# Branch ends, norms and next entries of a two-layer FP32 backbone, split into two halves of 320 tokens

## The diff under test

The last two down units of a feed-forward branch are taken together by a new `exit`: both units' products for tokens 0 to 319, then both units' for tokens 320 to 639. The output projection of the mixing goes in the same two halves. The norms on VectorE and ScalarE (`border`) run once per half. The sums over partitions stand between the products of TensorE's program (`sum_odd` for y, `sum_even`, block by block, for x). The next branch begins with a new `entry` (or `mix_entry`): its first two units by half. In the mixing the first two input units, in eight pieces, now come before the gates, and the order of their loads and splits follows. The result is stored in two halves. `LAST` is the sixth border.

```diff
+                    def entry(g, n):
+                        base, w = [claim(n), None], [up_weights(n), up_weights(n + 1)]
+                        for k in range(KT):
+                            pe.wait_ge(h_ready, HR(g, 0, k))
+                            for b in range(2):
+                                up_part(base[0], w[0], b, 0, k)
+                        sum_odd(g, 1)
+                        base[1] = claim(n + 1)
+                        for b in range(2):
+                            for k in range(KT):
+                                up_part(base[1], w[1], b, 0, k)
+                                if 6 <= b * KT + k < 6 + KT:
+                                    sum_even(g, 1, b * KT + k - 6)
+                        for k in range(KT):
+                            pe.wait_ge(h_ready, HR(g, 1, k))
+                            for b in range(2):
+                                last = up_part(base[0], w[0], b, 1, k)
+                        last.then_inc(sig.unit_done, 1)
+                        for b in range(2):
+                            for k in range(KT):
+                                last = up_part(base[1], w[1], b, 1, k)
+                        last.then_inc(sig.unit_done, 1)
+
+                    def exit(g):
+                        n = DOWNS(g) + KT - 2
+                        base = [claim(n), claim(n + 1)]
...
+                        for u in range(2):
+                            for k in range(GF_T):
+                                last = part(u, 0, k)
+                            last.then_inc(half_done, 1)
+                        for k in range(GF_T):
+                            last = part(0, 1, k)
+                            if k == 4:
+                                sum_odd(g, 0)
+                        last.then_inc(sig.unit_done, 1)
+                        for k in range(GF_T):
+                            last = part(1, 1, k)
+                            if k == GF_T - 1:
+                                last.then_inc(sig.unit_done, 1)
+                            if g < LAST and k < KT:
+                                sum_even(g, 0, k)
+                        if g == LAST:
+                            sum_odd(g, 1)
...
                     ffn(0, 0)
-                    sums(1, U_GATES)
-                    sums(2, U_GATES)
+                    exit(3 * l)
+                    mix_entry(3 * l)
                     gates()
-                    dense(11)
+                    dense(3)
...
+                    def mix_entry(g):
+                        pe.wait_ge(sig.split_done, SD(l, U_C))
+                        for k in range(KT):
+                            pe.wait_ge(h_ready, HR(g, 0, k))
+                            for p in range(2):
+                                feat(p, k)
+                        sum_odd(g, 1)
+                        pe.wait_ge(sig.split_done, SD(l, U_C + 1))
+                        for p in (2, 3):
+                            pe.wait_ge(sig.dense_act, N_ACT[p - 2])
+                            for k in range(KT):
+                                feat(p, k)
+                                if 6 <= (p - 2) * KT + k < 6 + KT:
+                                    sum_even(g, 1, (p - 2) * KT + k - 6)
+                        pe.wait_ge(sig.dense_act, N_ACT[3])
+                        for k in range(KT):
+                            pe.wait_ge(h_ready, HR(g, 1, k))
+                            for p in (4, 5):
+                                feat(p, k)
...
+                    def norm_out(g, a):
+                        cols = COLS[a]
+                        dve.wait_ge(rstd_ready, SS(g, a, 0))
                         for k in range(KT + 1):
                             if k < KT:
-                                dve.wait_ge(sig.y_scaled, KT * s + k + 1)
-                                V.tensor_tensor(yT[:, k, :], yT[:, k, :], rstd[:, :], ALU.mult).then_inc(sig.y_norm, 1)
+                                dve.wait_ge(y_scaled, SC(g, k, a))
+                                V.tensor_tensor(yT[:, k, cols], yT[:, k, cols], rstd[:, cols], ALU.mult)\
+                                    .then_inc(y_norm, 1)
...
+                for a in range(2):
+                    sp.wait_ge(x_ready, XR(LAST, a, KT - 1))
+                    sp.dma_start(O["y"][:, :, COLS[a]], xT[:, :, COLS[a]]).then_inc(y_out, 16)
+                sp.wait_ge(y_out, 32)
...
-                sp.dma_start(O["y"], xT).then_inc(y_out, 16)
-                sp.wait_ge(y_out, 16)
```

More of the change, by code:

```diff
@@ L57 @@
 GRP_U = GF_T + KT
-U_GATES = MOD_U + 2 * GRP_U
-U_C = U_GATES + 1
-U_A = U_C + 4
+U_C = MOD_U + 2 * GRP_U
+U_GATES = U_C + 2
+U_V = U_GATES + 1
+U_A = U_V + 2
 U_D = U_A + 4
@@ L67 @@
 FIRST_U = [0] + [MOD_U] * (DEPTH - 1)
-N_PIECE_UNITS = U_O2 + 1 - U_C
+N_PIECE_UNITS = U_O2 - U_C
+W_IN = [U_C, U_C + 1] + list(range(U_V, U_O1))
 SPLIT = list(range(MOD_U, U_ALL))
@@ L98 @@
 PRE = [[("pre", 2 * z + f, a) for f in range(2) for a in range(2)] for z in range(2)]
-PIECES = []
-for _u, _parts in ((U_C, FEAT), (U_C + 1, FEAT), (U_C + 2, TOK), (U_C + 3, TOK),
+PIECES = [(U_C + _u, "feat", _m, _a) for _a in range(2) for _u in range(2) for _m in range(2)]
+for _u, _parts in ((U_V, TOK), (U_V + 1, TOK),
                    (U_A, TOK), (U_A + 1, FEAT), (None, PRE[0]), (U_A + 2, FEAT), (U_A + 3, TOK),
@@ L348, in build @@
         gate_cols = once("gate_cols")
+        mrow_ready, mtr_done = once("mrow_ready"), once("mtr_done")
+        half_done = once("half_done")
+        y_sum = once("y_sum")
+        sq_ready, acc_add = once("sq_ready"), once("acc_add")
+        y_scaled, y_norm = once("y_scaled"), once("y_norm")
+        x_ready, x_sq = once("x_ready"), once("x_sq")
+        ss_done, rstd_ready = once("ss_done"), once("rstd_ready")
+        hmul_ready, h_upper, h_ready = once("hmul_ready"), once("h_upper"), once("h_ready")
         signals = [Signals(once, l) for l in range(DEPTH)]
-        whole = lambda n: n if n <= U_GATES else n - N_PIECE_UNITS
+        whole = lambda n: n if n < U_C else U_C if n == U_GATES else n - N_PIECE_UNITS
         UD = lambda n: whole(n) + 1 + SLOTS
@@ L489, in _ @@
                         if s == 0:
+                            for q in range(2):
+                                load(W_IN[q], SLOT_W, I["w_in"][l, q])
                             load(U_GATES, KT * 96, I["w_gates"][l])
-                            for q in range(15):
-                                load(U_C + q, SLOT_W, I["w_in"][l, q])
+                            for q in range(2, 15):
+                                load(W_IN[q], SLOT_W, I["w_in"][l, q])
                             for q in range(4):
@@ L542, in _ @@
                         if s == 0:
+                            for q in range(2):
+                                split(W_IN[q], SLOT_W)
                             split(U_GATES, KT * 96)
-                            for q in range(15):
-                                split(U_C + q, SLOT_W)
+                            for q in range(2, 15):
+                                split(W_IN[q], SLOT_W)
                             for q in range(4):
@@ L587, in mod_turn @@
                             last = mm(ps[:, c:c + 2], mrow[:, m * P:(m + 1) * P], C("pick"), start=True, stop=True)
[L588 to L607, removed]
@@ new lines, in mod_turn, with sum_front, sum_odd @@
+                        last.then_inc(mtr_done, 1)
+                    def sum_front():
+                        pe.wait_ge(acc_add, KT)
+                        for a in range(2):
+                            last = mm(ps[:, (2 + a) * BANK:(2 + a) * BANK + HALF], ones, rstd[:, COLS[a]],
+                                      start=True, stop=True)
+                        last.then_inc(ss_done, 1)
+                        pe.wait_ge(rstd_ready, 1)
+                    def sum_odd(g, a):
+                        pe.wait_ge(acc_add, SQ(g, KT - 1, a))
+                        if a and g < LAST:
+                            pe.wait_ge(rstd_ready, SS(g, 0, 1))
+                        mm(ps[:, (2 + a) * BANK:(2 + a) * BANK + HALF], ones, rstd[:, COLS[a]],
+                           start=True, stop=True).then_inc(ss_done, 1)
@@ L609, in feature_major, with sum_even @@
+                    def sum_even(g, a, k):
+                        b = (1 if a else 3) * BANK
+                        pe.wait_ge(x_sq, XR(g, a, k))
+                        last = mm(ps[:, b:b + HALF], ones, yT[:, k, COLS[a]], start=k == 0, stop=k == KT - 1)
+                        if k == KT - 1:
+                            last.then_inc(ss_done, 1)
                     def feature_major(base, w, x, cols=P, need=None):
@@ L647, in down, with up_part @@
                         feature_major(base, w, a2, need=need).then_inc(sig.unit_done, 1)
+                    def up_part(base, w, b, a, k):
+                        c = base + (2 * b + a) * BANK
+                        return three_pass(ps[:, c:c + HALF], (w[b][:, 0, k, :], w[b][:, 1, k, :]),
```

(253 more changed lines are left out.)

154 lines of the change are left out of this document (61 added, 93 removed).

## The program it belongs to

```python
def half_ffn(x, j, s):
    h = modulate(rmsnorm(x, g[2 * s]), mod[:, 3 * s], mod[:, 3 * s + 1])
    y = swiglu(h, p['ffn_w1'][l, j], p['ffn_w3'][l, j], p['ffn_w2'][l, j])
    return x + 0.5 * mod[:, 3 * s + 2][:, None] * rmsnorm(y, g[2 * s + 1])

x = half_ffn(x, 0, 0)
h = modulate(rmsnorm(x, g[2]), mod[:, 3], mod[:, 4])
y, new = token_mixing(h, p, l, ctx)
x = x + mod[:, 5][:, None] * rmsnorm(y, g[3])
x = half_ffn(x, 1, 2)
```

## The kernel as it stood

| what | before |
|---|---|
| median of 3 runs (lowest to highest) | 3085.62 us (3082.04 to 3087.03) |
| the profiled execution, and its span | 3083.82 us, 3082.0 us |
| TensorE matmul busy | 2858.8 us (93%) |
| VectorE busy | 1431.4 us (46%) |
| ScalarE busy | 576.8 us (19%) |
| GpSimd busy | 1529.6 us (50%) |
| mean granted TensorE clock | 0.958 |

### One profiled run, no edit

The page is one execution under the profiler, slowest core; times in us unless marked ns, Lnnn a source line. Parts: engine busy times, 40 slices in busy tenths (PEclk is TensorE's granted clock), DMA queues, the critical chain, the costliest instruction groups (busy, mean ns, idle before and its releaser), DMA issues.

```text
span 3082.0 us, 48688 instructions
## 1 busy us (share of the span) xinstructions
PE 2858.8 (93%) x19812; PEld 2754.5 (89%) x19812; DVE 1431.4 (46%) x1998; ACT 576.8 (19%) x972; POOL 1529.6 (50%) x1556
## 2 busy tenths in 40 slices
PE   6999999898888799999989999989988897999996
PEld 3999999798888699999979999979887787999996
DVE  4672672624646577211167627544456555110212
ACT  2100012312213520001131001131222244100111
POOL 2677676333222357655547766635332232555653
PEclk6999999899899899999989999989999898999998
DMA  7333342211102233321224324322011211122221
GB/s 283 126 135 128 130 144 100 92 48 44 45 28 97 84 105 137 105 82 61 83 75 157 134 105 156 110 80 107 32 46 45 84 54 42 68 70 87 68 67 56
DMA packets 55874, 285.25 MB, mean 93 GB/s; under 512 B 6144, under 2 KB 12160, under 8 KB 37312
## 3 DMA queue, kind: packets, MB, share of 16 engines
q1 hardware_dynamic: 48528, 262.84, 24.6%
q10 hardware_dynamic: 7216, 20.60, 1.8%
HBM read 273.45 MB, written 9.97 MB: 92 GB/s over the span
## 4 chain that ended last, share of the span: by engine, by line
PE 86%; DVE 6%; ACT 2%; issue 2%; DMA 1%; POOL 1%; DVEq 1%; ACTq 0%; SPq 0%; POOLq 0%
PE ps L566 26%; PE ps L567 25%; PE ps L568 25%; PE ps L769 1%; PE ps L598 1%; ACT arena L984 1%; PE ps L712 1%; PE ps L732 1%; DMA first_raw<-in_w_mod 1%; PE ps L752 1%; DVE arena L1423 1%; PE ps L776 1%; POOL wsplit L524 1%; PE ps L747 1%; PE ps L895 1%
## 5 line engine op out<-in xcount | busy, mean ns | idle before, releaser
L519 POOL TENSOR_SCALAR wsplit<-raw 128x512 fp32r<-128x512 f32 (+2 forms) x776 | 460.6, 622 | 1511.3 <-issue 876.5
L566 PE MATMUL ps<-h,wsplit 128*128 128x320 f32 (+1 forms) x3488 | 1095.7, 314 | 40.4 <-DVE h L1406 29.6
L567 PE MATMUL ps<-h,wsplit 128*128 128x320 f32 (+1 forms) x3488 | 1086.1, 311 | 0.0
L568 PE MATMUL ps<-h,wsplit 128*128 128x320 f32 (+1 forms) x3488 | 1085.7, 311 | 0.0
L524 POOL TENSOR_TENSOR wsplit<-raw,wsplit 128x512 fp32r<-128x512 f32 (+2 forms) x776 | 1076.0, 1418 | 0.0
L566 PEld LDWEIGHTS ps<-h,wsplit 128*128 128x128 f32 (+1 forms) x3488 | 661.5, 190 | 53.3 <-issue 27.4
L567 PEld LDWEIGHTS ps<-h,wsplit 128*128 128x128 f32 (+1 forms) x3488 | 662.1, 190 | 0.0
L568 PEld LDWEIGHTS ps<-h,wsplit 128*128 128x128 f32 (+1 forms) x3488 | 661.3, 190 | 0.0
L566 PE MATMUL ps<-hidden,wsplit 128*128 128x320 f32 x1408 | 435.4, 309 | 2.0 <-POOL wsplit L524 2.0
L567 PE MATMUL ps<-hidden,wsplit 128*128 128x320 f32 x1408 | 435.1, 309 | 0.0
L568 PE MATMUL ps<-hidden,wsplit 128*128 128x320 f32 x1408 | 435.1, 309 | 0.0
(11 more groups left out here) (176 smaller groups left out, 2537.2 us busy)
## 6 DMA issues: line engine op xcount, KB each, us to landing
raw<-in_w SPq DMA_DIRECT2D x88, 1024.0 KB, 5.3
raw<-in_w SPq DMA_DIRECT2D x64, 704.0 KB, 4.1
arena<-in_w_cols SPq DMA_DIRECT2D x60, 512.0 KB, 3.6
tile_b<-in_w_cols SPq DMA_DIRECT2D x60, 512.0 KB, 3.6
raw<-in_w_in SPq DMA_DIRECT2D x30, 1024.0 KB, 4.9
first_raw<-in_w_mod SPq DMA_DIRECT2D x12, 1024.0 KB, 5.0
raw<-in_w_out SPq DMA_DIRECT2D x8, 768.0 KB, 4.4
spill<-xT ACTq DMA_DIRECT2D x2, 2560.0 KB, 8.8
```

The source lines that it names most:

```text
L519: nc.gpsimd.tensor_scalar(w[:, 0, at], src[:, at], 1.0, 1.0, ALU.mult, ALU.mult)\
L566: mm(out, w[0], x[0], start=first, stop=False)
L567: mm(out, w[0], x[1], start=False, stop=False)
L568: return mm(out, w[1], x[0], start=False, stop=last)
```

## A guess before measuring

TensorE was taken to set the time, with 181 us lost at six branch ends; 155 would remain, so 26 less, minus 6 for semaphores and a slower clock: 3065 us, range 3042 to 3086.

## Timing with the edit

Slower: a run takes 1.6% more time than it did.

The changed kernel takes 3131.47 us (median; 3128.5 to 3135.36) against 3085.11 us: ratio 1.0156, 95% interval 1.0143 to 1.0168. It is 46 us slower, where 20 us less were forecast.

What follows compares the result with a forecast made beforehand.

Steps and rivals of the forecast that it cites:

- TensorE stands still only at the borders, about 181 us in six places: Before the change, TensorE idles or crawls only where branches end: about 2 x 33, 3 x 29 and 28 us.
- The exit claims both last units, 6 us at each of four exits: With two slots for split weights, the last unit's 5.7 us split starts only after the unit before the pair: 6 us.
- Some 18 of 29 us remain at a border, 21 into the mixing: After halving: sum matmuls 11 us, idle first h's, VectorE's pace 3 us; into the mixing also bank waits and gate chain.
- After the mixing squares and scales pace the halves, and 25 us remain: At the two borders after the output projection, squares and scales set the halves' pace; 25 us remain at each.
- At the end 24 of 28 us remain, the exit's 6 us among them: Of the 28 us tail after the last product, 24 us remain, including the exit's 6 us split wait.
- The strongest way to the other side: Half-sized operations cost three quarters of whole ones: each half norm grows 3 us, ten times; about 3096 us; slower given 0.09.

## Looking back

### Why the prediction was wrong

The change made the kernel 46 us slower, 3131 us, where 3065 us were forecast. Three costs came with the halves, and the largest, the main cause, is a collision: at the first exit the norm of half 0 now begins 15 us after TensorE takes up the last two units of the branch, instead of 27 us, while GpSimd's splits of the next branch's first two units come 17 and 33 us after that moment, instead of 10 and 19. So they run just while VectorE does the norm of half 0 and its first steps to h. VectorE then starts an operation of 320 tokens every 1.48 us instead of every 0.40. With those splits cut down to 16 columns a piece the changed kernel took 3092 us, 39 us less; the same cut in the kernel before gave 7 us.

- **TensorE stands still only at the borders, about 181 us in six places.** Not quite: it also waits some 75 us inside the two mixings and 25 us for its first loads, but these are the same before and after. The change shows at the borders, as forecast. In the two profiled runs, 52 us apart, the five inner borders take 9, 10, 13, 14 and 6 us longer and the end 1 us less, where the forecast had each of the six 4 to 5 us shorter.
- **The exit claims both last units, 6 us at each of four exits.** Right in mechanism and nearly in size: 6.4 us each. With the second unit claimed only when its turn came, 25 us went: 18.6 us of waits, and most of the rest is the slow products behind the long waits. At the first exit TensorE stood still for 6.4 us, and from 520.4 to 523.5 us its granted clock was 0.50, the lower level of 1.2 GHz.
- **Some 18 of 29 us remain at a border, 21 into the mixing.** This step failed, and it is the largest miss. It priced half a norm at half a whole one, about 6 us, as its counter-case shows, in which three quarters would add 3 us. Undisturbed the price holds: at the last border, where no split follows, the 16 operations of half 0 (y times the root, plus x) take 6.5 us. At the three inner feed-forward exits they took 12.5 us (535.9 to 548.3 us at the first), and the first steps to h were stretched by another 5 us. The price was taken from the kernel before, where the splits were nearly over when its norm began. When GpSimd would now run was not worked out, though the forecast followed the same two slots for the exit's own wait.
- **After the mixing squares and scales pace the halves, and 25 us remain.** This failed too, by some 9 us at each of two borders. Squares and scales are ScalarE's work, and that alone takes 1.65 us a step. But there was one buffer for the square: ScalarE couldn't write the next until VectorE had added the last, VectorE came to that addition only after h's lower part, and this waited for ScalarE's upper part, which ScalarE did after the square. Six of a half's eight steps took 2.95 us; with two buffers by turns it was 1.65 us, and the kernel took 3113 us, 18 us less.
- **At the end 24 of 28 us remain, the exit's 6 us among them.** Right for the tail after the last product, which fell from 28 to 18 us. The exit's wait of 6.4 us and the slow products behind it took most of that back.
- **What the halves themselves are worth.** Without the exits' waits the forecast would have been 3041 us (3065 less 4 x 6). With all three obstacles taken away, a late claim, thin splits and two square buffers, the kernel took 3044 us. Thin splits give 7 us in the kernel before as well, so about 3051 us is the figure to compare, 10 us over the forecast. The two terms that were missing, the collision (32 us, without those 7) and the ring (18 us), make 50 of the 66 us between forecast and result. Where the other 16 us come from was not tested; some 5 us of them are what the three edits gave together beyond their sum.
- **The strongest way to the other side was the wrong one.** It had half-sized operations at three quarters of the whole ones' cost. Undisturbed they start every 0.40 us, whole ones every 0.74 us, which is little more than half. At the feed-forward exits VectorE lost its time to GpSimd, not to the size of its operations.

The trace names the collision: VectorE's operations with both inputs in SBUF were long exactly while GpSimd split, and the addition with one input from PSUM was not (0.47 us within the second split). The Trainium skill, page "SBUF — State Buffer", section "Who interferes with whom", states the rule: a VectorE instruction with two SBUF inputs contends with a GpSimd instruction that reads SBUF, and the one that issues second is blocked until the first is over. This case's trace agrees: 1.48 us from one VectorE operation to the next, beside GpSimd operations of 1.48 us each.

### What to carry to other kernels

When a change moves a stretch of work in time, work out what every other engine will do in that stretch, and whether one of them shares anything with the engine that now holds the critical path; here the norm came sooner and the splits later, and they met. Prices read from a trace in which the two did not meet don't hold. Where VectorE takes turns with GpSimd, a cut into halves means twice as many operations, each of which may wait for a turn; no run here varied the size of the operations under a split, so how much of the loss that makes isn't shown. And two engines that hand each other one buffer form a ring: add up its whole round, not the work of the busier engine. A second buffer of 320 columns was worth 18 us here.

### What the runs showed of the hardware

An operation of VectorE on 320 columns with both inputs in SBUF started every 0.40 us alone, every 0.82 us beside GpSimd's one-input copies of 512 columns and every 1.48 us beside its two-input subtractions, so its price was GpSimd's. GpSimd lost less: its four subtractions took 5.93 us in that stretch and 5.02 us where VectorE did nothing (from 606.5 us on). After 6.4 us of idleness TensorE's first products stood 0.26 us apart instead of 0.15, at the lower clock level of 1.2 GHz; without the long waits the mean granted clock of the launch was 0.976 against 0.962.
